# The seam between a merge and the MLP after it, in token halves and block by block

### Which function is being tuned?

```python
def _rms(x, w):
    xf = x.astype(jnp.float32)
    y = xf * lax.rsqrt(jnp.mean(xf * xf, axis=-1, keepdims=True) + EPS)
    return y.astype(x.dtype) * w

def _modulate(xn, shift, scale):
    return xn * (1.0 + scale) + shift

def _merge(o_gdn, o_mla, gate_logits, w_branch_gdn, w_branch_mla, w_out):
    g_gdn, g_mla = jnp.split(gate_logits, N_BRANCH, axis=-1)
    y = jax.nn.sigmoid(g_gdn) * (o_gdn @ w_branch_gdn) + jax.nn.sigmoid(g_mla) * (o_mla @ w_branch_mla)
    return y @ w_out

def _sq_relu_mlp(h, w1, w2):
    return jnp.square(jax.nn.relu(h @ w1)) @ w2
...
        x = x + mod_x[2] * _merge(_gdn_out(o_gdn, z, gdn_out_norm[l]), o_mla, gates,
                                  w_branch_gdn[l], w_branch_mla[l], w_out[l])
        x = x + mod_x[5] * _sq_relu_mlp(_modulate(_rms(x, norm_mlp[l]), mod_x[3], mod_x[4]), w_mlp_in[l], w_mlp_out[l])
```

### What was edited?

At the merge's start, both branch inputs are split by ScalarE and VectorE ahead of the first gates. At its end, the last two tiles of `w_out2` (6 and 7) are made in halves of 256 tokens (NC is 256), in the order (half 0, tile 6), (0, 7), (1, 6), (1, 7), with the sum of squares of half 0 ahead of the last. The norm runs in halves too; its addition of the shift moves from VectorE's own operation into ScalarE's rounding and VectorE's subtraction. The first four tiles of the MLP take their weights in another order (`w_m1`: four chunks, each with two blocks of inputs for all four tiles), and are summed block by block into eight PSUM banks, one for each tile and half. The table for the root is loaded by name ahead of the output tiles. The MLP's later tiles go round all eight banks.

```diff
@@ Engine
+    def tables(self, f):
+        if self.e is not None and self.set != SETS[f]:
+            self.set = SETS[f]
+            self.e.preload_act_table_set(self.set)
@@ the order of weight chunks
-            columns("w_mlp1", range(k0, k0 + 16))
+            if k0 == 0:
+                rows("w_m1", 0)
+            columns("w_mlp1", range(k0 or 4, k0 + 16))
@@ merge_pe
-            for mt in range(8):
+            for mt in range(6):
                 b = mt % 4
                 whole(project(e, CI["w_out2", mt], KT, [(b, NT, *cols_of(mH, mL, NT), lambda k: [("m_lo", k)])]))
-                free[b] = [("x_mid", mt)]
-            fence(e, free[5])
-            sum_of_two(e, "pl", 5)
-            free[5], BK["pl"] = [("pl_ln",)], 5
+                free[b] = [("x_mid", mt, 1)]
+            out_half(e, 0, 6)
+            out_half(e, 0, 7)
+            out_half(e, 1, 6)
+            sum_half(e, 0, 2)
+            out_half(e, 1, 7)
+
+        def out_half(e, t, mt):
...
+            for k in range(KT):
+                o, r = k * 128, k * NT + t * NC
+                e.wait_ge(*at("m_lo", k))
+                m = three(e, P(b * 512, NC), R(w["hi"] + o, 128), R(w["raw"] + o, 128), R(mH + r, NC), R(mL + r, NC), k == 0,
+                          k == KT - 1)
...
+        def sum_half(e, t, b):
+            fence(e, [("pl_zadd", 5)] + free[b])
+            e.matmul(P(b * 512, NC), ONES, S(SQ["pl"][1] + t * NC, NC), True, False).then_inc(*up("pl_zsum", t, 0))
+            e.wait_ge(*at("pl_zsq", 6, t))
+            e.matmul(P(b * 512, NC), ONES, S(GA[0] + t * NC, NC), False, False).then_inc(*up("pl_zsum", t, 1))
+            e.wait_ge(*at("pl_zsq", 7, t))
+            e.matmul(P(b * 512, NC), ONES, S(GA[1] + t * NC, NC), False, True).then_inc(*up("pl_zsum", t, 2))
...
@@ merge_act (the same move of the branch split in merge_dve)
                 for g in range(2):
+                    if mt == 0:
+                        ev, hi, lo = (("y1", y1H, y1), ("y2", y2H, y2))[g]
+                        for k in range(KT):
+                            e.act(R(hi + k * NT, NT), S(lo + k * NT, NT), ACT.Copy).then_inc(*up(ev + "_hi", k))
...
                     e.act(S(GA[(2 * mt + g) % 6], NT), P(BK["gate", mt, g] * 512, NT), ACT.Sigmoid).then_inc(*up("gate", mt, g))
                     if mt == 0:
-                        ev, hi, lo = (("y1", y1H, y1), ("y2", y2H, y2))[g]
-                        for k in range(KT):
-                            e.act(R(hi + k * NT, NT), S(lo + k * NT, NT), ACT.Copy).then_inc(*up(ev + "_hi", k))
+                        hi_to(e, got, CI[branches_of(0)[g][0]][0])
...
+            e.tables(ACT.Ln)
+            for mt in range(7):
                 hi_to(e, got, CI["w_out2", mt][0] + 1)
                 if mt:
                     pl_square(e, mt - 1)
-            pl_square(e, 7)
+            for t, mt in ((0, 6), (0, 7), (1, 6)):
+                last_square(e, t, mt)
+            hi_to(e, got, M1[0])
+            pl_root(e, 0)
@@ mlp_pe
+            four(0, 0)
+            sum_half(e, 1, 3)
+            four(0, 1)
+            four(1, 0)
+            four(1, 1)
+            for i in (2, 3):
+                four(0, i)
+                four(1, i)
@@ mlp_pe, four(t, i): chunk i of w_m1, half t
+                for k in (2 * i, 2 * i + 1):
+                    e.wait_ge(*at("ml_lo", t, k))
+                    for j, b in enumerate(BANKS[t::2]):
...
+                        o, r = (k % 2) * 512 + j * 128, k * NT + t * NC
+                        m = three(e, P(b * 512, NC), R(w["hi"] + o, 128), R(w["raw"] + o, 128), R(HT + r, NC),
+                                  R(HN + r, NC), k == 0, k == KT - 1)
@@ mlp_act
-            root_act(e, "pl", R5, sums=("pl_zsum", 1))
-            for k in range(KT):
-                e.wait_ge(*at("ml_g", k))
-                e.act(R(HT + k * NT, NT), S(HN + k * NT, NT), ACT.Copy).then_inc(*up("ml_hi", k))
+            high(0, range(2))
+            last_square(e, 1, 7)
+            hi_to(e, got, M1[1])
+            high(0, range(2, 4))
+            pl_root(e, 1)
+            high(1, range(4))
+            hi_to(e, got, M1[2])
+            high(0, range(4, 6))
+            high(1, range(4, 6))
+            hi_to(e, got, M1[3])
+            high(0, range(6, 8))
+            high(1, range(6, 8))
+            for t, ev in ((0, ("act_h",)), (1, ("act_r", 0))):
+                for i in range(4):
+                    e.wait_ge(*(at("w_used", M1[3]) if t else at("m1_half")))
+                    e.act(S(actL + i * NT + t * NC, NC), P(BANKS[2 * i + t] * 512, NC), ACT.Relu).then_inc(*up(*ev, i))
+                hi_to(e, got, M1[3] + 1 + t)
...
@@ mlp_dve
+            def norm(t, ks):
+                for k in ks:
+                    o = k * NT + t * NC
+                    e.stt(S(HN + o, NC), S(XT + o, NC), S(A2 + k, 1), S(R5 + t * NC, NC), MU, MU).then_inc(*up("ml_a", t, k))
+                    if k > ks[0]:
+                        low(t, k - 1)
+                low(t, ks[-1])
...
+            e.wait_ge(*at("pl_rs", 0))
+            norm(0, range(2))
+            e.wait_ge(*at("w_used", CI["w_out2", 7][0]))
+            x_mid(e, 7, 1, NC, NC, 7)
+            lo_to(e, got, M1[1])
+            norm(0, range(2, 4))
+            e.wait_ge(*at("pl_rs", 1))
+            norm(1, range(4))
+            lo_to(e, got, M1[2])
+            norm(0, range(4, 6))
+            norm(1, range(4, 6))
+            lo_to(e, got, M1[3])
+            norm(0, range(6, 8))
+            norm(1, range(6, 8))
+            lo_to(e, got, M1[3] + 1)
```

More of the change, by code:

```diff
@@ L2789, in branches_of @@
             return [(("w_bg", mt), y1H, y1, "y1"), (("w_bm", mt), y2H, y2, "y2")]
-        def added(k):
-            return ("x_mid", k)
         def merge_sp(e, got):
@@ L2833, in merge_pe @@
                     free[b], BK["br", mt, g] = [("br", mt, g)], b
-            for mt in range(8):
+            for mt in range(6):
                 b = mt % 4
                 whole(project(e, CI["w_out2", mt], KT, [(b, NT, *cols_of(mH, mL, NT), lambda k: [("m_lo", k)])]))
-                free[b] = [("x_mid", mt)]
-            fence(e, free[5])
-            sum_of_two(e, "pl", 5)
-            free[5], BK["pl"] = [("pl_ln",)], 5
+                free[b] = [("x_mid", mt, 1)]
[5 more added lines that the diff above has]
+        def out_half(e, t, mt):
+            c, b = CI["w_out2", mt][0], 4 + 2 * t + mt - 6
+            w = chunks[c]
+            e.wait_ge(*at("w_lo", c))
+            fence(e, free[b])
+            for k in range(KT):
[3 more added lines that the diff above has]
+                          k == KT - 1)
+            if t:
+                m.then_inc(*up("w_used", c))
+            else:
+                m.then_inc(*up("o2_half", mt))
+            free[b] = [("x_mid", mt, t)]
+        def sum_half(e, t, b):
[5 more added lines that the diff above has]
+            e.matmul(P(b * 512, NC), ONES, S(GA[1] + t * NC, NC), False, True).then_inc(*up("pl_zsum", t, 2))
+            free[b], BK["pl", t] = [("pl_ln", t)], b
         def merge_act(e, got):
@@ L2867, in merge_act @@
                     pl_square(e, mt - 1)
-            pl_square(e, 7)
+            for t, mt in ((0, 6), (0, 7), (1, 6)):
+                last_square(e, t, mt)
+            hi_to(e, got, M1[0])
+            pl_root(e, 0)
         def pl_square(e, k):
-            e.wait_ge(*at("x_mid", k))
+            e.wait_ge(*at("x_mid", k, 1))
             if k >= 2:
@@ L2874, in pl_square, with last_square, pl_root, pl_pool @@
             e.act(S(SQ["pl"][k % 2], NT), S(XT + k * NT, NT), ACT.Square).then_inc(*up("pl_zsq", k))
+        def last_square(e, t, mt):
+            e.wait_ge(*at("x_mid", mt, t))
+            e.act(S(GA[mt - 6] + t * NC, NC), S(XT + mt * NT + t * NC, NC), ACT.Square).then_inc(*up("pl_zsq", mt, t))
+        def pl_root(e, t):
+            row = S(R5 + t * NC, NC)
+            e.wait_ge(*at("pl_zsum", t, 2))
+            e.act(row, P(BK["pl", t] * 512, NC), ACT.Ln, scale=1.0 / 1024, bias=S(EPS6, 1)).then_inc(*up("pl_ln", t))
+            e.wait_ge(*at("pl_ln", t))
+            e.act(row, row, ACT.Exp, scale=-0.5).then_inc(*up("pl_rs", t))
+        def pl_pool(e):
+            for i in range(1, 6):
+                e.wait_ge(*at("pl_zsq", i))
+                if i > 1:
+                    e.wait_ge(*at("pl_zadd", i - 1))
+                e.tt(S(SQ["pl"][i % 2], NT), S(SQ["pl"][i % 2], NT), S(SQ["pl"][1 - i % 2], NT), AD).then_inc(*up("pl_zadd", i))
         def merge_dve(e, got):
             fence(e, latent_end)
+            for g, (key, hi, lo, ev) in enumerate(branches_of(0)):
+                lo_to(e, got, CI["w_gate", 8 * g][0])
+                for k in range(KT):
+                    e.wait_ge(*at(ev + "_hi", k))
+                    e.tt(R(lo + k * NT, NT), S(lo + k * NT, NT), R(hi + k * NT, NT).bitcast(F32), SU).then_inc(*up(ev + "_lo", k))
+                lo_to(e, got, CI[key][0])
             for mt in range(8):
```

(117 more changed lines are left out.)

### Where does the old version spend its time?

How to read it: one execution, slowest core, us unless ns; L and a number is a source line. 1 busy time by engine, 2 the same in 40 slices (tenths; PEclk the granted TensorE clock), 3 DMA queues, 4 the chain that set the end, 5 groups by cost and what they waited for, 6 DMA issues and landing times.

```text
span 2442.6 us, 29369 instructions
## 1 busy us (share of the span) xinstructions
PE 2338.0 (96%) x11798; PEld 1880.8 (77%) x11798; DVE 1291.4 (53%) x1982; ACT 961.9 (39%) x1672; POOL 343.1 (14%) x338
## 2 busy tenths in 40 slices
PE   6999998989999997999999999999999999899999
PEld 3677787768878884899998898776666788688887
DVE  3344547457757426766666777424464533542442
ACT  3235344443222225544534545345544422431331
POOL 0000214131101110232222333100111001000000
PEclk9999998999999998999999999999999999899999
DMA  4220222225565222110000011110101334232332
GB/s 159 78 67 29 83 99 96 86 104 172 185 212 188 62 74 80 61 57 27 27 27 18 18 35 53 35 53 20 41 20 53 104 109 135 70 97 95 95 98 83
DMA packets 60037, 195.69 MB, mean 80 GB/s; under 512 B 6656, under 2 KB 11520, under 8 KB 59520
## 3 DMA queue, kind: packets, MB, share of 16 engines
q1 hardware_dynamic: 59904, 193.83, 24.1%
HBM read 187.25 MB, written 6.55 MB: 79 GB/s over the span
## 4 chain that ended last, share of the span: by engine, by line
PE 89%; DVE 7%; ACT 2%; issue 1%; POOL 1%; DMA 0%; SPq 0%; DVEq 0%; ACTq 0%
PE ps L132 84%; PE ps L135 4%; DVE sb L165 2%; DVE sb L157 2%; DVE r L157 1%; ACT sb L144 1%; ACT r L144 1%; DVE r L165 1%; POOL sb L157 0%; ACT L142 0%; DVE sb L162 0%; DMA sb<-in_w_aq 0%; POOL sb L148 0%; SPq L186 0%; POOL sb L162 0%
## 5 line engine op out<-in xcount | busy, mean ns | idle before, releaser
L132 PE MATMUL ps<-r 128*128 128x512 f32 (+1 forms) x7032 | 1606.1, 387 | 46.4 <-DVE r L157 20.3
L132 PEld LDWEIGHTS ps<-r 128*128 128x128 f32 x7032 | 1282.7, 190 | 328.2 <-issue 48.1
L132 PE MATMUL ps<-sb 128*128 128x128 f32 (+5 forms) x3768 | 694.8, 332 | 49.4 <-ACT sb L144 32.0
L157 DVE TENSOR_TENSOR r<-sb,r 128x1024 fp32r<-128x1024 f32 (+3 forms) x413 | 431.1, 1054 | 446.4 <-ACT r L144 445.4
L132 PEld LDWEIGHTS ps<-sb 128*128 128x128 f32 x3768 | 505.2, 191 | 196.3 <-issue 110.1
L144 ACT ACTIVATE r<-sb 128x1024 fp32r<-128x1024 f32 (+3 forms) x437 | 377.9, 884 | 601.3 <-PE ps L132 452.1
L157 POOL TENSOR_TENSOR sb<-sb 128x512 f32<-128x512 f32 (+3 forms) x222 | 265.6, 1203 | 1552.4 <-ACT sb L144 990.8
L144 ACT ACTIVATE sb<-ps 128x512 f32<-128x512 f32 (+2 forms) x526 | 232.5, 462 | 515.8 <-PE ps L132 340.7
L157 DVE TENSOR_TENSOR sb<-ps,sb 128x512 f32<-128x512 f32 (+3 forms) x274 | 162.2, 602 | 214.0 <-PE ps L132 207.1
L165 DVE SCALAR_TENSOR_TENSOR sb<-sb 128x512 f32<-128x512 f32 (+5 forms) x232 | 242.8, 1057 | 38.4 <-ACT sb L144 36.3
L144 ACT ACTIVATE sb<-sb 128x512 f32<-128x512 f32 (+6 forms) x300 | 153.8, 528 | 75.2 <-POOL sb L157 26.2
(11 more groups left out here) (24 smaller groups left out, 189.3 us busy)
## 6 DMA issues: line engine op xcount, KB each, us to landing
sb<-in_w_mlp SPq DMA_DIRECT2D x64, 512.0 KB, 3.5
sb<-in_w_mod SPq DMA_DIRECT2D x48, 512.0 KB, 4.6
sb<-in_w_qkv SPq DMA_DIRECT2D x24, 512.0 KB, 3.7
sb<-in_w_g SPq DMA_DIRECT2D x20, 512.0 KB, 3.9
sb<-in_w_u SPq DMA_DIRECT2D x20, 512.0 KB, 4.0
sb<-in_w_out SPq DMA_DIRECT2D x16, 512.0 KB, 3.6
sb<-in_w_down SPq DMA_DIRECT2D x16, 512.0 KB, 3.7
sb<-in_w_gate SPq DMA_DIRECT2D x16, 512.0 KB, 3.7
```

Of the source, the lines that this page charges most:

```text
L132: return QUIET if self.e is None else self.e.matmul(o, l, r, start=start, stop=stop)
L157: return QUIET if self.e is None else self.e.tensor_tensor(o, a, b, op)
```

### How long did it take before?

| | |
|---|---|
| time, median of 3 runs | 2443.28 us (2442.37 to 2444.06) |
| the profiled execution's own time | 2444.46 us |
| its span | 2442.6 us |
| TensorE busy | 2338.0 us (96%) |
| VectorE busy | 1291.4 us (53%) |
| ScalarE busy | 961.9 us (39%) |
| chain that ended last: TensorE, VectorE, ScalarE | 89%, 7%, 2% |
| mean granted clock of TensorE | 0.985 of full speed |

### Faster or slower?

Faster: a run takes 0.53% less time than it did.

| | before | after |
|---|---|---|
| time, median | 2442.87 us (4 runs, 2442.37 to 2444.06) | 2430.12 us (4 runs, 2429.49 to 2430.78) |
| ratio | | 0.9947, 95% interval 0.993 to 0.9964 |
| span of the profiled execution | 2442.6 us | 2428.6 us |
| TensorE busy | 2338.0 us | 2328.2 us |
| VectorE, ScalarE busy | 1291.4, 961.9 us | 1289.7, 964.2 us |

The kernel became 12.75 us faster by the medians, 14.0 us by the spans of the two profiled executions; 0.47 us of the spans' difference arose ahead of the merge, where nothing was changed (the first gate matmul stands at 1898.06 instead of 1898.53).

What follows compares the result with a forecast made beforehand. TensorE was taken to bound the kernel, with 5.2 us saved at the merge's start and 9.2 us at its end, together 14.4 us, to 2428.9; with 1 us allowed for the clock the forecast was 2430 us, range 2425 to 2435.5.

Steps and rivals of the forecast that it cites:

- The start: Merge's start: splitting the branch inputs ahead of the gates gives back 3.3 us of wait and 1.9 us, together 5.2 us.
- the 1.9: First branch tile at the merge's start: 1.9 us regained, as it took 7.3 us against a steady 5.44, the clock having dropped.
- the 43.5: Merge's end before the change: eight tiles at the steady pace take 43.5 of 50.1 us, the rest wait and slow matmuls.
- The price of halves: Merge's end, new order: 288 matmuls of 256 columns at 0.125 us each, 36.0 us; at 0.136 the end saves about 6.
- the strongest way to a slower kernel: Merge's end: 191 ns weight loads not hidden, 288 matmuls take 55 us, the end loses 7; 2445 us; chance of slower 0.03.
- The waits at the end: Merge's end, new order: about 0.7, 1.2 and 0.6 us for normed blocks, 0.9 us for the fifth tile's weights.
- The six small sums: Merge's end, new order: six small sums, put at 1.5 us within the 40.9 us.
- the microsecond for the clock: Allowance of 1 us on the total for the clock falling in one of the small waits.
- the 9.2 us at the end: Merge's end: the changed order takes 40.9 us where 50.1 us were taken, saving 9.2 us.

### Why was the prediction right, and where steps of it missed?

**The outcome.** The forecast was 2430 us, the measurement 2430.12. What made the kernel faster is that TensorE no longer waits at the merge's start, where 5.2 us came off, and that at its end it waits less and is no longer held to the pace at which normed blocks come, where 9.0 us came off (from the sixth output tile to the fourth MLP tile 50.11 us before; now 41.13, with the 0.97 us counted that TensorE loses right behind it). With the branch inputs split ahead of the first gates, and nothing else, the kernel took 0.9974 of its time (6.4 us less); with the table for the root loaded early and the norm cut to two VectorE operations a block as well 0.9955 (11.0 less); with the first four MLP tiles summed block by block as well 0.9945 (13.4 less), all without token halves. The full change took 0.9947.

**The start.** The prediction gave 5.2 us: 3.3 for the wait, 1.9 for slow matmuls behind it. The first branch tile ended 5.20 us earlier, and with this split alone 5.17 us were still there 160 us later. That most of the 1.9 belongs to the clock was shown by filling the wait with matmuls that nothing reads: the clock stayed at 1.00 and 1.54 us came back with the wait still in place. The Trainium skill (TensorE: Matmul & The Clock Gate, What's actually happening) says that a monitor sets the clock by how busy the engine has lately been; this trace agrees, with 0.50 behind the wait and 1.00 behind the filled one.

**What the end cost before.** The first step that missed is a count. The prediction took the work between the end of the sixth output tile and that of the fourth MLP tile for eight tiles, 43.5 us at the steady pace, which leaves 6.6 of the 50.1 us for the wait and the slow matmuls. There are six tiles (two of output and four of the MLP, and the 288 half-width matmuls that it counts for the new order are six tiles as well): 6 x 5.44 = 32.6 us. So 17.5 us were lost there: 8.65 from the end of the eighth output tile to the first MLP matmul (2073.80 to 2082.45), 8.1 in the first MLP tile, which took 13.58 us instead of 5.44 (2082.45 to 2096.03), and 0.7 in the second. The forecast's sum does not use the 43.5, so its total stood, but the largest loss beside the wait is not named in it: the first MLP tile ran at the pace of the normed blocks, one every 1.79 us for three matmuls. The clock was the smaller part of that, since with the waits filled, at a clock of 1.00, this tile still took 13.26 us, and with the shorter norm, which brings a block every 1.32 us, 9.73 us.

**The price of halves.** The prediction took 0.125 us for a matmul of 256 columns, from a mean of 0.136 over all that the kernel before has, and feared that a weight load of 191 ns might not hide behind it. It was 0.120 (24 in 2.88 us), against 0.227 for 512 columns (24 in 5.44). So the strongest way to a slower kernel, 288 matmuls at the pace of their loads, did not come about: loads that are listed with some 190 ns each overlap with each other or with matmuls. The Trainium skill (TensorE: Matmul & The Clock Gate, Back-to-back issue gap) gives N / 2.4 + 2.5 ns for the gap of an isolated matmul at the full clock, and about 131 ns a matmul for a stream of loads and matmuls of 512 columns. By an estimate from the first, the gaps would be 109 and 216 ns; the trace has about 11 ns more in both forms, and at 512 columns 227 ns where the second figure is 131.

**The waits at the end.** Worked out from the order of instructions were 0.7, 1.2, 0.6 and 0.9 us; the trace shows 0.66, 0.54, 1.15 and 0.62. The kinds were right, three for normed blocks and one for the fifth tile's weights; the sizes of the second and third were exchanged. Both of these blocks stand behind the split of a weight chunk, and ScalarE began to round the third chunk only at 2082.36, after 2.23 us of waiting for TensorE. From the sixth output tile to where the fifth MLP tile runs on, 40.9 us were forecast; it was 41.13, if the stretch behind the fourth tile is charged with the 0.97 us that it grew by.

**The terms that missed, and luck.** One microsecond was allowed for a clock that falls in a small wait. It stayed at 1.00 in every window of the profiled execution from 2057 to 2101. That is one execution: its mean granted clock over the span was 0.993, that of the other three 0.989 to 0.991, and where the clock fell in those is not shown. The six small sums were put at 1.5 us and took about 2.5: 1.10 from the first row of them to the tile behind it (2066.35 to 2067.45), and 1.46 for the second row. What was not in the sum at all is the table load ahead of the output tiles. ScalarE does 1.28 us of it right before it rounds the next weights, TensorE waits 0.37 us for them, and the sixth output tile comes 0.62 us later than with the start's split alone (159.85 against 159.23). In the kernel after:

```profile
2026.71 1.28 ACT L151 ACT_TABLE_LOAD   x1
...
2028.00 1.06 ACT L144 ACTIVATE r<-sb 128x1024 fp32r<-128x1024 f32 x1
...
2030.38 3.93 PE L132 MATMUL ps<-r 128*128 128x512 f32 x16 [0.37 <-DVE r L163]
```

Nor does the sum have the last microsecond or so of the 41.13; part of it is what a stop of the stream costs beside its idle time (last section below). Against these stand the matmuls (34.6 us where 36.0 were taken), the waits (3.0 for 3.4) and the microsecond for the clock. The errors nearly cancel: the mechanism was right in the main, and that the total came so near is luck.

**What the prediction left together and the runs took apart.** It put the 9.2 us at the end down to the new order as a whole. Without halves and without block order, the early table load and the shorter norm already bring the stretch behind the sixth output tile from 49.07 to 44.33 us; how much of that is due to which of the two, no run tells. Block order brings it to 41.54; halves to 41.13 with their late fifth tile. The halves turn one wait of 3.96 us and a slow stretch behind it into four small waits, but they pay for it with longer matmuls: 288 x 0.120 = 34.6 us for what whole tiles do in 144 x 0.227 = 32.7. Whether they help at all is not settled by the times.

### What carries over to other kernels?

Where TensorE waits for a chain across other engines, look first for work on that chain that can be done earlier (here an input that was ready over 6 us before it was split, and a table load) or with fewer operations, and then for an order in which each piece that arrives feeds several tiles: here a block that fed three matmuls (0.7 us) left TensorE at the pace of the producer (1.32 us a block), one that fed twelve (2.7 us) didn't. Cutting work into halves to hide the chain was worth at most half a microsecond in the traces once these were done. A load moved off the chain still takes its time on its engine (TensorE waited 0.37 us behind it), so it is worth trying where that engine isn't about to feed TensorE; no run here tried another place.

### What did the hardware show that was not expected?

- After the same wait of 6.05 us and the same matmuls behind it, the granted clock came back within 5.5 us of the first matmul in one execution (0.54 in the window that ends at 2082, 1.00 in the next; the kernel with the start's split alone), while in the kernel before it was still 0.50 after 13.5 us (in the window from 2092 to 2096). The first gained 1.04 us there, with nothing changed. The Trainium skill (TensorE: Matmul & The Clock Gate, What's actually happening) says that the monitor runs freely and isn't started by the kernel's work, so that the point of change shifts, by half a microsecond either way. The two traces agree that it shifts, but they lie some 8 us apart; why so far, no run here shows.
- The table load costs ScalarE 1.28 us and no more: in the kernel after, the next activation starts 0.01 us behind it (2026.71 + 1.28, then 2028.00).
- A wait costs TensorE's stream more than its idle time in the profile. The waits of 0.37 us (behind the table load) and 0.62 us (for the fifth tile's weights) moved the marks behind them by 0.62 and 0.97 us. Part of the rest shows in the busy time before a stop: the 96 matmuls of 256 columns ahead of the wait of 0.62 us are listed with 11.75 us, where an unbroken stream takes 11.52 (96 x 0.120), 0.23 less.
